# A hybrid diffusion layer: the first four token tiles as one group, and the order of its front stage

**Profiler page.** The page is one execution under the profiler, slowest core; times in us unless marked ns, Lnnn a source line. Parts: engine busy times, 40 slices in busy tenths (PEclk is TensorE's granted clock), DMA queues, the critical chain, the costliest instruction groups (busy, mean ns, idle before and its releaser), DMA issues.

```text
span 1126.7 us, 18453 instructions
## 1 busy us (share of the span) xinstructions
PE 1069.3 (95%) x6515; PEld 944.5 (84%) x6515; DVE 772.5 (69%) x1555; ACT 557.1 (49%) x1045; POOL 104.5 (9%) x115
## 2 busy tenths in 40 slices
PE   4989999999999999999899999999999789999997
PEld 2889988888988898888788888778888769898896
DVE  3578767867876786777688688678789666445443
ACT  3542336554663664476477477477477442121111
POOL 0000100000000000000000000000001244352430
PEclk9999999999999999999999999989999999999999
DMA  8823636883984698299489488569579975443630
GB/s 347 330 93 101 206 130 137 168 202 71 182 171 142 137 183 219 53 180 204 150 182 178 94 180 177 139 144 185 111 169 244 263 254 194 139 172 109 203 131 38
DMA packets 319136, 189.01 MB, mean 168 GB/s; under 512 B 256198, under 2 KB 299206, under 8 KB 318028
## 3 DMA queue, kind: packets, MB, share of 16 engines
q1 hardware_dynamic: 305228, 165.97, 60.7%
q10 hardware_dynamic: 13824, 21.96, 5.9%
HBM read 94.27 MB, written 32.78 MB: 113 GB/s over the span
## 4 chain that ended last, share of the span: by engine, by line
PE 62%; DVE 14%; DMA 9%; ACT 6%; SPq 5%; issue 4%; DVEq 0%; ACTq 0%
PE d_ps_pairs L108 15%; PE s_ps_pairs L108 10%; PE y_ps L2130 10%; PE b_ps L108 8%; PE o_ps_pairs L996 5%; DMA xl<-pl 5%; PE v_ps L108 4%; DVE pl L1689 3%; SPq L1120 3%; DVE mn L1612 3%; ACT pr L1375 2%; ACT ph L1395 2%; PE s_ps_pairs L1246 2%; DMA gt<-gates_d 2%; PE v_ps L411 1%
## 5 line engine op out<-in xcount | busy, mean ns | idle before, releaser
L108 PE MATMUL d_ps_pairs<-h,wt 128*128 128x384 f32 (+4 forms) x1848 | 354.8, 348 | 4.1 <-ACT craw L1413 3.4
L108 PEld LDWEIGHTS d_ps_pairs<-h,wt 128*128 128x128 f32 x1848 | 321.5, 190 | 27.0 <-ACT craw L1413 6.4
L108 PE MATMUL s_ps_pairs<-h,wt 128*128 128x512 f32 (+1 forms) x864 | 171.7, 356 | 0.7 <-DVE wt L1710 0.4
L1375 ACT ACTIVATE pr<-s_ps_pairs,mx 128x896 f32<-128x896 f32 (+1 forms) x128 | 124.8, 978 | 77.1 <-DVE mx L1634 76.8
L108 PEld LDWEIGHTS s_ps_pairs<-h,wt 128*128 128x128 f32 x864 | 141.6, 189 | 23.1 <-ACT pr L1375 0.7
L1689 DVE SCALAR_TENSOR_TENSOR pl<-pr,rden,ph 128x896 f16<-128x896 f32 (+1 forms) x128 | 140.1, 1116 | 28.2 <-DMA xl<-pl 20.3
L1395 ACT ACTIVATE ph<-pr,rden 128x896 f16<-128x896 f32 (+1 forms) x128 | 124.7, 1011 | 8.3 <-issue 4.9
L2130 PE MATMUL y_ps<-wo,mg 128*128 128x512 f32 (+1 forms) x504 | 115.3, 389 | 4.6 <-DVE wo L1821 4.6
L2130 PEld LDWEIGHTS y_ps<-wo,mg 128*128 128x128 f32 x504 | 92.1, 190 | 26.4 <-issue 5.8
L1612 DVE TENSOR_REDUCE mn<-s_ps_pairs 128x2 f32<-128x1024 f32 x64 | 78.2, 1221 | 28.6 <-PE s_ps_pairs L1249 25.2
L108 PE MATMUL b_ps<-og,wb 128*128 128x256 f32 x720 | 88.3, 283 | 3.6 <-DVE wb L1821 3.5
(11 more groups left out here) (223 smaller groups left out, 1623.6 us busy)
## 6 DMA issues: line engine op xcount, KB each, us to landing
wraw<-in_w_gate SPq DMA_DIRECT2D x24, 512.0 KB, 4.3
gt<-gates_d SPq DMA_DIRECT2D x40, 256.0 KB, 4.6
wada<-in_w_mod SPq DMA_DIRECT2D x6, 1024.0 KB, 9.6
gates_d<-craw ACTq DMA_DIRECT2D x30, 192.0 KB, 3.0
oz<-gates_d SPq DMA_DIRECT2D x20, 256.0 KB, 4.4
oz<-o_d SPq DMA_DIRECT2D x20, 256.0 KB, 3.9
x_f<-in_x SPq DMA_DIRECT2D x10, 512.0 KB, 6.4
y<-y_f SPq DMA_DIRECT2D x9, 512.0 KB, 2.7
```

What stands on the lines that cost most here:

```text
L108: mm = eng.matmul(out, lhs(a, k), rhs(b, k), start=(k == 0 and i == 0), stop=(k == n_k - 1 and i == 2))
L1375: act.activation(probs_run(s, t, pb * STEPS + s), scores_run(s, t), ACT.Exp, bias=mx[:, t:t + 1], scale=-1.0, accum_out=den[:, t:t + 1]).t ...
```

**Timings so far.**

- time, median of 3 runs (range): 1133.01 us (1131.08 to 1134.87)
- the profiled execution: 1128.62 us, span 1126.7 us, mean granted clock 0.992
- busy share of the span: PE, PEld, DVE, ACT, POOL: 95%, 84%, 69%, 49%, 9%
- chain that ended last, by engine: PE 62%, DVE 14%, DMA 9%, ACT 6%, SP's queue 5%
- mean DMA: 168 GB/s
- first value products at the later rate (six in 1.15 us): start at 27.74 us
- the 256-wide steps: modulate, copy, subtract: 0.57, 0.29, 0.43 us
- DVE's rotary steps of keys(0): 70.52 to 74.50 us
- first product of the next stage: 135.83 us

**Reference program.**

```python
def _project(x, shift, scale, w_in):
    h = _rmsnorm(x) * (1.0 + scale) + shift        # shift, scale, gate = silu(c) @ w_ada + b_ada
    p = h @ w_in                                   # qa ka va za | qb kb vb zb | ga gb
...
oa = neighbourhood attention (8 heads, window 8 x 16, learned bias) + cached context keys
ob = sliding-window grouped-query attention (8 q heads, 2 kv heads, +-128, rotary, sink) + cached context keys
ya = (oa * silu(za)) @ w_br_a ; yb = (ob * silu(zb)) @ w_br_b
h = sigmoid(ga) * ya + sigmoid(gb) * yb
y = rmsnorm(x + gate * (h @ w_out)) * final_norm_g
```

**Change tried.** The first four tiles become one group, loaded as four single tiles. ACT squares tiles 0 and 2, DVE tiles 1 and 3, with one root and one reciprocal for all; DVE then normalises tiles 0 and 1 and ACT tiles 2 and 3. The second group (tiles 4 to 7) is shared in the same way, and its squares stand ahead of the second half's weight split on ACT while its normalisation stands behind it on both engines. The conditioning vector, the bias columns, the selector and the identity move from SP's queue to ACT's. PE does modulation and transposes of two feature blocks ahead of the value products; units 4 and 5 stand together ahead of the second group's transposes, whose last two chunks go into the middle of keys_chunk(1). The squares' elementwise output goes to buffers that are free at the time (x1, and for the second group vout, junk, craw and gw). SP loads gates, cached values and stores behind the second group's squares instead of behind the normalisation of the first tiles. The diff, cut to its core (lines in brackets stand for what they name):

```diff
--- before.py
+++ after.py
+    spare = vout[:, :, :].rearrange("p a b -> p (a b)")
-    XG = [(0, 2), (2, 2), (4, 4), (8, 2)]
+    XG = [(0, 4), (4, 4), (8, 2)]
-    CHUNK = ([(g, k) for k in range(KD) for g in range(2)]
-             + [(g, k) for g in range(2, NX) for k in range(KD)])
+    CHUNK = [(g, k) for g in range(NX) for k in range(KD)]
...
     def modulated(i):
-        c0 = 256 * (i % 4) if narrow(i) else 512 * (i % 2)
-        return h32[...][:, c0:c0 + n]
+        return h32[...][:, 512 * (i % 2):512 * (i % 2) + n]
     def x(g):
-        return (x0[:, 0:2, :], x0[:, 2:4, :], x1, x2)[g]
+        return (x0, x1, x2)[g]
... SP
-        (ccol, bcol, sel; load_first_x(); ident; load_x(1))
+        for t in range(FIRST_TILES):
+            load_first_x(t)
         load_slab(0)
         load_values_keys(0)
-        load_slab(1)
-        load_slab(2)
+        for k in range(1, 4):
+            load_slab(k)
         load_values_keys(1)
-        load_slab(3)
...
         sp.wait_ge(sq_done, FIRST_TILES)
-        load_x(2)
+        load_x(1)
...
-        load_x(3)
-        sp.wait_ge(xn_done, XG[2][0])
+        load_x(2)
+        sp.wait_ge(sq_done, XG[2][0])
         load_gate(0)
... TensorE
-        (transposed(0), transposed(1), then modulation(0), columns(0))
+        modulation(0)
+        transposed(0)
+        columns(0)
+        modulation(1)
+        transposed(1)
         for k in range(KD):
-            if k + 1 < KD:
-                modulation(k + 1)
-            first_values(0, k)
+            first_values(k, range(1))
             if k + 1 < KD:
                 columns(k + 1)
-                transposed(2 * (k + 1))
-            first_values(1, k)
-            if k + 1 < KD:
-                transposed(2 * (k + 1) + 1)
+            if k + 2 < KD:
+                modulation(k + 2)
+            first_values(k, range(1, FIRST_TILES))
+            if k + 2 < KD:
+                transposed(k + 2)
         for k in range(KD):
             keys_chunk(0, k)
         value_unit(4)
-        for j in range(3):
-            transposed(2 * KD + 2 * j); transposed(2 * KD + 2 * j + 1); value_unit(5 + j)
-        transposed(2 * KD + 6); transposed(2 * KD + 7)
+        value_unit(5)
+        for j in range(2):
+            transposed(KD + 2 * j); transposed(KD + 2 * j + 1); value_unit(6 + j)
+        transposed(KD + 4); transposed(KD + 5)
         pe.wait_ge(k_raw, 1)
         for k in range(KD):
+            if k == 4:
+                transposed(KD + 6); transposed(KD + 7)
             keys_chunk(1, k)
... ScalarE
+        def normalise_rest(g):
+            act.wait_ge(rstd_done, g + 1)
+            for t in range(2, n):
+                act.activation(x(g)[:, t, :], x(g)[:, t, :], ACT.Copy, scale=rstd[:, t0 + t:t0 + t + 1]).then_inc(xn_done, 1)
...
+        for dst, src in ((ccol[:, :, :], "c_col"), (sel[:, :], "sel"), (bcol[:, :], "b_col"), (ident[:, :], "ident")):
+            act.dma_start(dst, io[src]).then_inc(small_in, 16)
+        act.wait_ge(small_in, 64)
...
         square(0, 0)
+        square(0, 2)
         root(0)
-        square(1, 0)
-        root(1)
+        normalise_rest(0)
... (loop: modulate(k) for modulate(2k), modulate(2k + 1)); after value(0..3):
-        for t in range(XG[2][1]):
-            square(2, t)
-        root(2)
+        square(1, 0)
+        square(1, 2)
+        root(1)
         for m in range(len(VK)):
             values_high(m)
+        normalise_rest(1)
         keys(0)
         value(4)
+        value(5)
         (modulate and value of the second group as on TensorE; then)
+        for t in range(XG[2][1]):
+            square(2, t)
+        root(2)
         keys(1)
... VectorE
-            for t in range(n):
+            for t in range(2):
                 dve.tensor_scalar(x(g)[:, t, :], ..., rstd[:, t0 + t:t0 + t + 1], None, ALU.mult).then_inc(xn_done, 1)
...
-        square_too(1, x_in0b); normalise(0); square_too(3, x_in[1]); normalise(1)
+        square_too(0, 1)
+        square_too(0, 3)
+        normalise(0)
... after value(0..3):
-        normalise(2)
+        square_too(1, 1)
+        square_too(1, 3)
         for m in range(len(VK)):
             values_low(m)
+        normalise(1)
         value(4)
-        (parts(16), parts(17), then keys(0), value(5), ...)
+        keys(0)
+        value(5)
+        for j in range(2):
+            parts(KD + 2 * j); parts(KD + 2 * j + 1); value(6 + j)
+        for i in range(KD + 4, 2 * KD):
+            parts(i)
+        normalise(2)
```

More of the change, by code:

```diff
@@ L152, in front @@
     PROMPT_K = KGROUPS - 1
-    small_in, ident_in, const_set, table_in = (sem(n) for n in ("small_in", "ident_in", "const_set", "table_in"))
-    x_in = [sem(f"x_in{g}") for g in range(NX)]
-    x_in0b = sem("x_in0b")
+    small_in, const_set, table_in = (sem(n) for n in ("small_in", "const_set", "table_in"))
+    x_in = [sem(f"x_in{t}") for t in range(FIRST_TILES)]
     slab_in = [sem(f"slab_in{i}") for i in range(RING)]
@@ L241, in load_x, with load_first_x @@
             sp.dma_start(x(g)[:, :, :], io["x"][t0 * P:(t0 + n) * P, :].rearrange("(t p) d -> p t d", p=P)
[L242 to L247, removed]
+                         ).then_inc(x_in[g - 1], 16)
+        def load_first_x(t):
+            sp.dma_start(x0[:, t, :], io["x"][t * P:(t + 1) * P, :]).then_inc(x_in[t], 16)
         def load_slab(k):
@@ L402, in transposed, with first_values @@
             mm.then_inc(xt_done, 1)
-        def first_values(g, k):
-            t0, n = XG[g]
-            pe.wait_ge(lo_done, CHUNK.index((g, k)) + 1)
+        def first_values(k, tiles):
+            pe.wait_ge(lo_done, k + 1)
             pe.wait_ge(wv_lo, k // 2 + 1)
-            for t in range(t0, t0 + n):
+            for t in tiles:
                 for i, (a, b) in enumerate(((0, 0), (0, 1), (1, 0))):
@@ L431, in value_unit @@
             t, n = UNITS_V[u]
-            pe.wait_ge(lo_done, KD * max([t0 <= t < t0 + tn for t0, tn in XG].index(True) + 1, 2))
+            pe.wait_ge(lo_done, KD * ([t0 <= t < t0 + tn for t0, tn in XG].index(True) + 1))
             pe.wait_ge(v_hi, u - 3)
@@ L504, in square @@
             n = XG[g][0] + t
-            if t == 0:
-                act.wait_ge(x_in[g], 16)
-            if n > 0 and g > 0:
+            act.wait_ge(x_in[t if g == 0 else g - 1], 16 if g == 0 else 32)
+            if g == 2:
                 act.wait_ge(sq_done, n)
-            act.activation(x1[:, t, :] if g == 0 else junk[:, :], x(g)[:, t, :], ACT.Square, accum_out=ss[:, n:n + 1]).then_inc(sq_done, 1)
+            to = x1[:, t, :] if g == 0 else spare[:, 0:D] if (g, t) == (1, 2) else junk[:, :]
+            act.activation(to, x(g)[:, t, :], ACT.Square, accum_out=ss[:, n:n + 1]).then_inc(sq_done, 1)
         def root(g):
@@ L590, in _ @@
                 first_values_high(k // 2)
-            modulate(2 * k)
-            modulate(2 * k + 1)
+            modulate(k)
             if k % 2 == 0:
@@ L596, in _ @@
             value(u)
+        square(1, 0)
+        square(1, 2)
+        root(1)
+        for m in range(len(VK)):
+            values_high(m)
+        normalise_rest(1)
+        keys(0)
+        value(4)
+        value(5)
+        for j in range(2):
+            modulate(KD + 2 * j)
+            modulate(KD + 2 * j + 1)
+            value(6 + j)
+        for i in range(KD + 4, 2 * KD):
+            modulate(i)
         for t in range(XG[2][1]):
@@ L599, in _ @@
         root(2)
[L600 to L612, removed]
         keys(1)
@@ L615, in _ @@
             value(8 + j)
-            modulate(3 * KD + 2 * j)
-            modulate(3 * KD + 2 * j + 1)
+            modulate(2 * KD + 2 * j)
+            modulate(2 * KD + 2 * j + 1)
         for u in range(12, 16):
@@ L737, in _ @@
         dve.tensor_copy(pick_r[:, :], pick[:, :]).then_inc(const_set, 1)
-        square_too(1, x_in0b)
+        square_too(0, 1)
+        square_too(0, 3)
         normalise(0)
-        square_too(3, x_in[1])
-        normalise(1)
         for k in range(KD):
@@ L745, in _ @@
                 first_values_low(k // 2)
-            parts(2 * k)
-            parts(2 * k + 1)
+            parts(k)
             if k % 2 == 0:
@@ L751, in _ @@
             value(u)
-        normalise(2)
+        square_too(1, 1)
+        square_too(1, 3)
         for m in range(len(VK)):
             values_low(m)
+        normalise(1)
         value(4)
-        for j in range(3):
+        keys(0)
+        value(5)
+        for j in range(2):
+            parts(KD + 2 * j)
+            parts(KD + 2 * j + 1)
+            value(6 + j)
+        for i in range(KD + 4, 2 * KD):
+            parts(i)
+        normalise(2)
+        for j in range(4):
+            value(8 + j)
             parts(2 * KD + 2 * j)
             parts(2 * KD + 2 * j + 1)
-            if j == 0:
-                keys(0)
-            value(5 + j)
-        parts(2 * KD + 6)
-        parts(2 * KD + 7)
-        normalise(3)
-        for j in range(4):
-            value(8 + j)
```

(2 more changed lines are left out.)

52 lines of the change are left out of this document (21 added, 31 removed).

**Forecast.** TensorE, busy 95%, bounds the kernel, so time is won only where it idles or runs slowly. 1.2 + 0.4 + 0.6 + 3.6 + 1.5 - 0.6 = 6.7 us off 1133.0 gives 1126.3; range 1123 to 1129, whole 1120 to 1132.

**Outcome.** New time over old: 0.9907, so faster.

The changed kernel takes 1121.22 us (median of 5 runs, 1118.47 to 1123.85) against 1131.08 us (5 runs, 1129.54 to 1134.87): ratio 0.9907, interval 0.9879 to 0.9934. Of the 1133.01 us that the forecast started from that is 10.5 us (7.5 to 13.7), where 6.7 was forecast. Timed again it is 0.9918 (0.9893 to 0.9943), 9.3 us of the same 1133.01. The profiled execution took 1118.47 us, its span 1116.7 (1126.7 before); the next stage's first product starts at 128.85 (135.83), so 7.0 of the 10.0 us of span lie in front.

The account below looks back on a forecast made before the run.

Parts of the forecast that it names:

- Step 1: Start: x issued sooner as four tiles, small loads on ACT's queue, shared squares and normalisation; gain 1.2 us (-1 to 3).
- Step 2: Product loop: fewer group switches on PE, 512-wide parts still hidden behind its work; gain 0.4 us (0 to 0.8).
- Step 3: Last block of the product loop: PE's 0.60 us wait for the last modulated block goes; gain 0.6 us.
- T: End of the last first-half value product; 52.2 us in the old profile, forecast at 50.0.
- Rival B: Start: high clock level comes sooner, 12.9 us after PE begins work, at 25.5; time 1123; chance 0.11.
- Steps 4 to 6: Wait for the value split shrinks, gain 3.6 us; clock level behind it, gain 1.5; second token group, loss 0.6.
- rival A: Store on SP's queue lands late, moving the wait to ACT's unit 4 and keys_chunk(1); 1128.7 or 1131.1; chance 0.18.
- Rival C: Product loop: low clock level stays through it as PE waits for 512-wide parts; slower, 1139; chance 0.08.

Follow-up runs that it names:

- e_small_on_sp: Changed kernel with the four small loads back on SP's queue, three ahead of x, the identity behind x's second tile; ratio 0.9916 to the kernel before.
- b_warm: Kernel before plus TensorE products that no one reads, 48 from 1.3 us on and 16 between the first transposes; ratio 1.0011 to the kernel before.
- b_split_only: Kernel before with tiles 4 to 7's squares shared, the second half's weight split ahead of their normalisation, gates loaded behind the squares; ratio 0.9951.
- e_best3: Changed kernel with Silu waiting for the conditioning vector alone, filled last block with sooner squares and split, 36 unread products of ones; ratio 0.9928 to before.
- e_warm_silu: Changed kernel with Silu waiting for the conditioning vector alone and 56 unread products of ones on TensorE from 1.3 us on; ratio 0.9940 to before.
- e_best: Changed kernel with Silu waiting for the conditioning vector alone, 56 unread products of ones in front, filled last block with sooner squares and split; ratio 0.9933.

**Why the prediction was right.**

The kernel is faster, by an amount inside the whole range of 1120 to 1132. The forecast's own range, 1123 to 1129, it misses: 1121.22 us were measured, and 1133.01 less 10.5 is 1122.5. Of the mechanism the split and the level behind it are right, the start and the last block are wrong, and part of the gain came where the forecast had nothing. By its own steps:

- **Step 1 failed.** 1.2 us were forecast. The move and the split loads brought x and slab 0 sooner than I had it (VectorE's last square starts at 8.77, slab 0 lands at 11.4), but the price that I put at its early end came at nearly its late one: landing at 9.16 where 7.1 was free. First transposes at 15.93, not 14.6; first product at 20.27, in between the 20.83 and 19.93 of the two profiles before. (The 14.80 that the prediction calls the first transposes are those of tiles 2 and 3; those of tiles 0 and 1 stood at 10.66.) The Trainium skill (DMA: Bandwidth & Descriptors, "Issuing engines are not separate DMA queues") says that transfers of all issuing engines interleave on the same DMA engines: the trace agrees, 3.9 and 7.0 us to landing where the kernel before has 1.6 and 4.4 for the same two loads.
- **Step 2 held in size** (blocks of 3.74 for 3.79, some 0.3 us in six), and the cover too: no wait in blocks 0 to 6, while one block ahead costs 0.3 in each.
- **Step 3 failed.** The wait grew from 0.6 to 1.2. The columns end at 45.06 and stand before nine products that end at 46.49, with no modulation or transposes: 1.4 us of cover, against a chain of 2.6 from the columns' end to the product at 47.66. The prediction's own numbers, a chain of 2.5 and nine products of 1.7, give a wait of 0.8 instead of none; I had looked only at what was turned earlier.
- **T was 49.7 as forecast (50.0), by luck.** The level rose 4.4 us sooner than in the profile that I subtracted from. Against the second profile of the kernel before (T 49.12) steps 1 to 3, forecast at 2.2 us, gave nothing. The next stage's start, 128.85 where 129 was forecast, is met by the same luck. Rival B's rule for the rise, 12.9 us behind the start of TensorE's work, did not hold: from modulation(0) on it was 11.8 us here and 7.2 in `e_small_on_sp`.
- **Steps 4 to 6 held.** Wait 4.0 to 0.25, unit 4 at 3.7, waits in keys_chunk(1) small: from T to the next stage 4.4 and 4.6 us less, forecast 3.6 + 1.5 - 0.6 = 4.5. The first value store, issued at 56.72, landed 6.0 us later, and ScalarE's copy of unit 4 started at 62.77, 13.1 behind T, where I had T + 12 to 13. The copy of unit 5 waited for the second store until 64.48. No wait of rival A came on TensorE: 0.2 us in keys_chunk(1), where I had 0.6. Rival C did not come: from 23.2 us on no block was at the low level.
- **What the sum lacks** is 2.6 to 3.8 us of the timed gain. They are not in front: 132.82 to 128.85 is 4.0, or 7.0 with the late rise. Behind the front it is 3.1 us in the first pair of profiles and 5.1 in the second, where the prediction had "Later stages keep their order ... nothing". In the first attention stage (up to its last value product with cached keys) the three profiles in the old order, `b_warm` with them, took 403.1 to 405.5 us and all eleven others 397.9 to 401.2. TensorE's waits there for the transposes of `xl`, in the kernel before and in the changed one, each profiled again:

```profile
PE o_ps_pairs L996 <- DMA xl<-pl: 8.8, 6, 3.9
```

```profile
PE o_ps_pairs L995 <- DMA xl<-pl: 7.3, 5, 2.3
```

They are 8.8 to 10.6 us in the three and 4.3 to 7.3 in the others, `b_split_only` among these with 7.3. So shared squares and the new place of SP's wait, or what they shift, go with shorter waits one stage later. Why stays open. Some of SP's transposes take longer than the usual 1.24 us at the same places in its list (the 11th took 1.8 to 3.1 us and the 83rd 1.5 to 3.0 in all fourteen profiles), and some places differ between programs: the 31st is above 1.5 us in the three old ones and in `b_split_only`, the 32nd in the ten others. But `b_split_only` has the short stage all the same, so these places do not explain it.

The granted clock is a second candidate. Behind the front the clock's record has 13.7 and 29.2 us at the low level in the two profiles of the kernel before, and 8.0 and 18.9 in the two of the changed one. If each of these costs a half microsecond, since a product takes nearly twice as long there (an estimate), that is 2.9 and 5.2 us, about the whole 3.1 and 5.1. In the timed runs the mean granted clock is 0.990 for the kernel before (11 runs) and 0.994 for the changed one (6 runs beside them), which includes the low stretch right behind the old wait for the split. It does not hold as a rule, though: over all fourteen profiles the part behind the front spreads over 11.7 us, and with this half taken off over 15. So neither candidate is shown, and what puts the level down behind the front was not tried.

Of the 10.5 us, then, the split, its order and SP's wait are 5.5 (`b_split_only`), and the two blocks ahead are what the grouping needs: without them the four-tile group with the split (0.9963, 0.9949 to 0.9978) is no better than the pairs with the split (0.9951, 0.9934 to 0.9968). The rest can't be divided further by runs that vary by this much.

**What to carry to other kernels.**

Work moved ahead of the last moment pays where it stands behind a wait that ends in idle TensorE time: here one reordering of two engines' lists, with one wait of SP's moved, took half of the gain, while the amount of work stayed the same. Before a difference to one profile is explained, take a second profile of the old kernel: 3 of the 7 us in front were the difference between its own two profiles, mostly the level's moment. And when steps are put ahead by some blocks, count the cover of the last ones apart, where the work that hides the chain has run out.

**What the runs showed of the hardware.**

- The end of the low level at the start varied from 21.6 to 27.6 us over three profiles with TensorE in one order (the kernel before twice, `b_split_only`); T was 52.25 with the late one and 49.12 and 49.15 with the others, where the first product also came 0.6 to 0.9 us sooner. The granted-clock column reads 1.00 ahead of it; only durations show it.
- Small loads on a second queue wait among large ones: 8 KB took 3.9 us and 64 KB 7.0 beside x, against 1.6 and 4.4 on one queue ahead of or between its tiles.
- With TensorE at work from 1.3 us the level rose at 5.1 to 6.7, and fell at 15.3 (`e_best3`) and 22.2 (`b_warm`) after stretches with 1.1 to 1.3 us of waits; in `e_warm_silu` and `e_best` it stayed high through the front.
- What came behind the front took from 987.8 to 999.5 us over fourteen profiles, with the same program text there, and had 8.0 to 29.2 us at the low level.
